# A new block order and a larger weight ring in a decoder layer on eight cores

**Trace summary.** How to read it: one execution, slowest core, us unless ns; L and a number is a source line. 1 busy time by engine, 2 the same in 40 slices (tenths; PEclk the granted TensorE clock), 3 DMA queues, 4 the chain that set the end, 5 groups by cost and what they waited for, 6 DMA issues and landing times.

```text
span 289.3 us, 7469 instructions; the slowest of 8 cores (278.8 to 289.3 us)
## 1 busy us (share of the span) xinstructions
PE 246.2 (85%) x3225; PEld 192.1 (66%) x3225; DVE 165.5 (57%) x353; ACT 112.0 (39%) x173; POOL 40.9 (14%) x21
## 2 busy tenths in 40 slices
PE   6899999999789798797979689897988778898580
PEld 2688888887567676685768653397866667777360
DVE  1529902495963883887387330645556556655845
ACT  3446310044543480745347500213344334443720
POOL 0659832000030311303030000000000000000000
PEclk9799999999899999999999999979999999999877
DMA  6999999968443553826356299999999999999101
GB/s 152 306 332 318 330 342 322 331 208 280 156 145 93 200 186 108 272 66 246 89 204 175 92 315 296 319 187 403 314 317 339 326 338 332 310 321 416 58 2 36
DMA packets 20167, 69.33 MB, mean 240 GB/s; under 512 B 2273, under 2 KB 2529, under 8 KB 20135
## 3 DMA queue, kind: packets, MB, share of 16 engines
q1 hardware_dynamic: 20135, 68.86, 73.8%
HBM read 68.58 MB, written 0.26 MB: 238 GB/s over the span
## 4 chain that ended last, share of the span: by engine, by line
PE 53%; DVE 13%; ACT 10%; issue 9%; DMA 9%; POOL 2%; POOLq 1%; DVEq 0%; SPq 0%; ACTq 0%
PE ps L714 52%; DMA ring<-w_stream_in 9%; POOL ring_lo L322 2%; DVE sb_t L578 2%; ACT w_hi L338 2%; PE ps L851 1%; DVE sb_z L557 1%; DVE sb_t L581 1%; DVE ring_lo L651 1%; ACT sb_t L400 1%; ACT sb_t L396 1%; ACT sb_t L398 1%; ACT k_parts L382 1%; POOLq L199 1%; ACT sb_t L402 1%
## 5 line engine op out<-in xcount | busy, mean ns | idle before, releaser
L714 PE MATMUL ps<-x1T,ring 128*64 128x64 f32 (+1 forms) x1408 | 49.7, 228 | 9.6 <-issue 8.6
L714 PEld LDWEIGHTS ps<-x1T,ring 128*64 128x64 f32 x1408 | 46.1, 141 | 16.5 <-issue 16.5
L322 POOL TENSOR_TENSOR ring_lo<-ring,w_hi 128x1024 fp32r<-128x1024 f32 x16 | 39.4, 2472 | 106.2 <-ACT w_hi L338 97.8
L338 ACT ACTIVATE w_hi<-ring 128x1024 fp32r<-128x1024 f32 x37 | 38.6, 1050 | 17.2 <-DMA ring<-w_stream_in 17.1
L714 PE MATMUL ps<-x_hi,w_hi 128*128 128x512 f32 x72 | 28.8, 400 | 9.9 <-POOL ring_lo L322 9.9
L651 DVE TENSOR_TENSOR ring_lo<-ring,w_hi 128x1024 fp32r<-128x1024 f32 x22 | 26.8, 1224 | 14.7 <-ACT w_hi L338 14.7
L714 PE MATMUL ps<-own,ring 128*64 128x66 f32 x768 | 27.1, 227 | 2.1 <-DVE q_low_sel L524 2.1
L714 PEld LDWEIGHTS ps<-own,ring 128*64 128x64 f32 x768 | 25.0, 140 | 5.6 <-issue 5.6
L714 PE MATMUL ps<-x_lo,w_hi 128*128 128x512 f32 x72 | 28.1, 390 | 0.0
L714 PE MATMUL ps<-w_hi,a_parts 128*128 128x512 f32 x44 | 20.9, 475 | 5.4 <-DVE ring_lo L651 3.4
L714 PE MATMUL ps<-x_hi,ring_lo 128*128 128x512 f32 x64 | 25.0, 390 | 0.0
(11 more groups left out here) (110 smaller groups left out, 316.4 us busy)
## 6 DMA issues: line engine op xcount, KB each, us to landing
ring<-w_stream_in SPq DMA_DIRECT2D x122, 512.0 KB, 12.3
x_raw<-xT_in SPq DMA_DIRECT2D x8, 256.0 KB, 10.6
ring<-w_stream_in SPq DMA_DIRECT2D x2, 256.0 KB, 5.7
vb_row<-rows_in SPq DMA_DIRECT2D x1, 512.0 KB, 9.8
ln_rows<-rows_in SPq DMA_DIRECT2D x2, 256.0 KB, 14.5
own<-x_own_in SPq DMA_DIRECT2D x1, 264.0 KB, 14.9
x_tokens<-x_rows_in SPq DMA_DIRECT2D x1, 264.0 KB
out_dram<-y SPq DMA_DIRECT2D x2, 128.0 KB, 2.3
```

What stands on the lines that cost most here:

```text
L322: nc.gpsimd.tensor_tensor(ring_lo[:, n % RING, :], ring[:, n % RING, :], plain(w_hi[:, j % HI_SLOTS, :]), ALU.subtract).then_inc(lo_ready, 1)
L338: nc.scalar.activation(w_hi[:, j % HI_SLOTS, :], ring[:, n % RING, :], ACT.Copy).then_inc(hi_ready, 1)
L714: return nc.tensor.matmul(out_, lhs, rhs, start=start, stop=stop, skip_group_check=True)
```

**Timings so far.**

| what | value |
| --- | --- |
| time, median of 3 runs | 301.13 us (289.64 to 302.95) |
| the profiled execution | 291.07 us |
| its span on the slowest core | 289.3 us |
| TensorE busy (PE) | 246.2 us, 85% |
| VectorE busy (DVE) | 165.5 us, 57% |
| ScalarE busy (ACT) | 112.0 us, 39% |
| GpSimd busy (POOL) | 40.9 us, 14% |
| read from HBM | 68.58 MB, 238 GB/s over the span |

**Computes.**

```python
def reference(x, ...):                       # x: (1, 512, 1024) float32
    h = x @ w_in + b_in
    q_sb, k_sb, v_sb, q_fx, k_fx, v_fx, f_logit, g_sb, g_fx = split(h)
    o_sb = stick_breaking_attention(q_sb, k_sb, v_sb)      # 8 heads of 64
    o_fx = forgetting_attention(q_fx, k_fx, v_fx, cumsum(log_sigmoid(f_logit)))  # 8 heads of 64
    merged = sigmoid(g_sb) * (o_sb @ w_proj_sb) + sigmoid(g_fx) * (o_fx @ w_proj_fox)
    x = layer_norm(ALPHA * x + merged @ w_out)
    u_gate, u_val = split(x @ w_up)                        # 2816 columns each
    a = gelu(causal_depthwise_conv(u_gate, w_conv, b_conv)) * u_val
    return layer_norm(ALPHA * x + a @ w_down)
```

**Patch.** The order of the blocks in the stream is new: the projection of unit u stands in unit u + 3, behind the keys, and the last three stand behind the units. Each projection now has its two PSUM banks to itself (those of the scores, or 0 and 1 for unit 6) and is read out by VectorE into mg, where the units of a branch are added up. The gates are applied at the end. ScalarE copies the high parts of three key blocks ahead of the units, and after each forgetting unit those of the two units that follow the next one; its parts of the next unit's keys now stand inside the stick-breaking chain. VectorE reads the query of the next unit inside the unit before. The ring has 22 slots; from block 65 on, eight more are used, in the memory of x, and from block 75 on two more, in that of sb_r and fx_p. A load is issued only once the block four ahead of it in the stream has landed. There are four high buffers in place of six. Tiles of the LayerNorm part move to other places in memory, and x_tokens and ln_rows are loaded at other points of the stream.

```diff
+PROJ_LAG = 3
+ORDER = [("value", k) for k in range(KB)] + [("forget", 0)]
+for _u in range(UNITS):
+    ORDER += [("query", _u), ("key", _u)] + ([("proj", _u - PROJ_LAG)] if _u >= PROJ_LAG else [])
+    ORDER += [("gate", 2 * _u), ("gate", 2 * _u + 1)]
+ORDER += [("proj", _u) for _u in range(UNITS - PROJ_LAG, UNITS)]
+ORDER += [("out", k) for k in range(KB)]
+N_OF = {block: n for n, block in enumerate(ORDER)}
...
-RING = 20
-HI_SLOTS = 6
+RING = 22
+IN_FLIGHT = 4
+X_SLOTS, H_SLOTS = 8, 2
+SLOTS = RING + X_SLOTS + H_SLOTS
+N_X = n_key(UNITS - 1) + 1 + RING
+N_H = N_X + X_SLOTS + 2
+def places():
+    queue, held, count = list(range(RING)), {}, {}
+    slots, prior, rounds = [], [], []
+    for n in range(N_BLOCKS):
+        if n == N_X:
+            queue = list(range(RING, RING + X_SLOTS)) + queue
+        if n == N_H:
+            queue = list(range(RING + X_SLOTS, SLOTS)) + queue
+        slot = queue.pop(0)
+        queue.append(slot)
+        slots.append(slot)
+        prior.append(held.get(slot))
+        rounds.append(count.get(slot, 0))
+        held[slot], count[slot] = n, count.get(slot, 0) + 1
+    return slots, prior, rounds
+SLOT, PRIOR, ROUND = places()
+HI_SLOTS = 4
...
+def proj_bank(u):
+    return 0 if u == UNITS - 2 else SCORE_BANK
...
+                if PRIOR[n] is not None:
+                    used(sp, PRIOR[n])
+                elif SLOT[n] >= RING + X_SLOTS:
+                    sp.wait_ge(turned, UNITS)
+                elif SLOT[n] >= RING:
+                    used(sp, n_key(UNITS - 1))
                 if n >= RING:
-                    used(sp, n - RING)
-                sp.dma_start(ring[:, n % RING, :], w_stream[n, :, :]).then_inc(raw_in[n % RING], 16)
+                    arrived(sp, n - IN_FLIGHT)
+                sp.dma_start(raw(n), w_stream[n, :, :]).then_inc(raw_in[SLOT[n]], 16)
...
+            for u in range(3):
+                high(n_key(u))
...
+            def key_parts(u):
                 used(act, n_key(u))
                 for e in range(2):
                     own_rows = rows_of(e)
                     nc.scalar.activation(k_parts[own_rows, e, :], bank((u + 1) % 2)[own_rows, :], ACT.Identity,
                                          bias=col[own_rows, COL_K + u:COL_K + u + 1]).then_inc(k_high, 1)
-                for e in range(2 if u % 2 == 1 else 0):
+            def key_sums(u):
+                for e in range(2):
                     act.wait_ge(k_high, 2 * u + e + 1)
                     nc.scalar.activation(k_sums[rows_of(e), e, :], plain(k_parts[rows_of(e), e, :]), ACT.Copy).then_inc(k_again, 1)
-                if u > 0:
-                    turned_copy(u - 1)
-                if 1 < u + 1 < UNITS:
-                    high(n_key(u + 1))
+            for u in range(UNITS):
+                p = u // 2
                 if u % 2 == 0:
+                    key_parts(u)
+                    if u > 0:
+                        turned_copy(u - 1)
                     act.wait_ge(sb_masked, p + 1)
                     if p > 0:
@@ -398,14 +481,20 @@
                     nc.scalar.activation(sb_t[0:NQ], sb_t[0:NQ], ACT.Exp, scale=-1.0).then_inc(sb_exped, 1)
                     act.wait_ge(sb_exped, p + 1)
                     nc.scalar.activation(sb_t[0:NQ], sb_t[0:NQ], ACT.Ln, bias=1.0).then_inc(sb_lned, 1)
+                    key_parts(u + 1)
                     act.wait_ge(sb_logged, p + 1)
                     nc.scalar.activation(sb_t[0:NQ], sb_t[0:NQ], ACT.Exp).then_inc(sb_weighed, 1)
+                    key_sums(u + 1)
+                    turned_copy(u)
                 else:
                     for e in range(2):
                         act.wait_ge(fx_maxed, 2 * p + e + 1)
                         nc.scalar.activation(fx_p[0:NQ, e, :], fx_p[0:NQ, e, :], ACT.Exp, bias=fx_nmax[0:NQ, e:e + 1],
                                              scale=-1.0, accum_out=fx_sum[0:NQ, e:e + 1]).then_inc(fx_exped, 1)
+                    for v in (u + 2, u + 3):
+                        if v < UNITS:
+                            high(n_key(v))
...
-                            nc.vector.tensor_copy(q_high[place, e, :], q_t[rows_of(e), :]).then_inc(q_doubled, 1)
+                            nc.vector.tensor_scalar(q_high[place, e, :], job_place(j, rows_of(e)),
+                                                    col[rows_of(e), COL_Q + index:COL_Q + index + 1], HEAD_DIM ** -0.5,
+                                                    ALU.add, ALU.mult).then_inc(q_doubled, 1)
+                    dve.wait_ge(q_whole, index + 1)
...
+            def read_proj(u):
+                for g in range(2):
+                    if g == 0:
+                        dve.wait_ge(proj_half, u + 1)
+                    else:
+                        used(dve, n_proj(u))
+                    place, fresh = mg[:, u % 2, 4 * g:4 * g + 4, :], four(proj_bank(u) + g)
+                    if u < 2:
+                        nc.vector.tensor_copy(place, fresh).then_inc(proj_read, 1)
+                    else:
+                        dve.wait_ge(proj_read, 2 * (u - 2) + g + 1)
+                        nc.vector.tensor_tensor(place, place, fresh, ALU.add).then_inc(proj_read, 1)
...
-                read_job("query", u)
                 if u == 0:
+                    read_job("query", 0)
...
+                if u >= PROJ_LAG:
+                    read_proj(u - PROJ_LAG)
...
+                    read_job("query", u + 1)
...
+            read_proj(UNITS - 2)
             turned_copy(UNITS - 1)
-            read_job("mix", UNITS - 1)
             dve.wait_ge(gated, 1)
-            for b, g in ((0, 0), (0, 1), (1, 0), (1, 1)):
+            for branch in range(2):
+                dve.wait_ge(proj_read, 2 * (UNITS - 1 - branch))
+                nc.vector.tensor_tensor(mg[:, branch], mg[:, branch], gT[:, KB * branch:KB * (branch + 1), :],
+                                        ALU.mult).then_inc(mg_done, 1)
+                if branch == 0:
+                    read_job("mix", UNITS - 1)
+            dve.wait_ge(mg_done, 2)
+            nc.vector.tensor_tensor(mg[:, 0], mg[:, 0], mg[:, 1], ALU.add).then_inc(mg_done, 1)
+            dve.wait_ge(mg_done, 3)
+            for g in range(2):
                 if g == 0:
-                    dve.wait_ge(proj_done, b + 1)
-                else:
-                    used(dve, N_PROJ + PAIRS * (b + 1) - 1)
-                nc.vector.tensor_tensor(mg[:, g, b], four(PROJ_BANKS[g][b]), gT[:, KB * b + 4 * g:KB * b + 4 * g + 4, :],
-                                        ALU.mult).then_inc(mg_done, 1)
-                if b == 0:
-                    continue
-                dve.wait_ge(mg_done, 3 + g)
-                nc.vector.tensor_tensor(mT[:, 4 * g:4 * g + 4, :], mg[:, g, 0], mg[:, g, 1], ALU.add).then_inc(merged, 1)
-            used(dve, n_key(UNITS - 1))
+                    dve.wait_ge(proj_half, UNITS)
+                else:
+                    used(dve, n_proj(UNITS - 1))
+                ds = slice(4 * g, 4 * g + 4)
+                nc.vector.tensor_tensor(mg[:, 1, ds, :], four(proj_bank(UNITS - 1) + g), gT[:, KB + 4 * g:KB + 4 * g + 4, :],
+                                        ALU.mult).then_inc(last_gated, 1)
+                dve.wait_ge(last_gated, g + 1)
+                nc.vector.tensor_tensor(mT[:, ds, :], mg[:, 0, ds, :], mg[:, 1, ds, :], ALU.add).then_inc(merged, 1)
...
                 pe.wait_ge(job_read, JOB["query", u] + 1)
+                if u >= PROJ_LAG:
+                    pe.wait_ge(proj_read, 2 * (u - PROJ_LAG + 1))
...
+            def scores_read(u):
+                if u % 2 == 0:
+                    pe.wait_ge(sb_masked, u // 2 + 1)
+                else:
+                    pe.wait_ge(fx_maxed, u + 1)
+            def project(u):
+                n, b = n_proj(u), u // 2 + PAIRS * (u % 2)
+                if u == UNITS - 2:
+                    pe.wait_ge(k_ready, 2 * UNITS)
+                elif u == UNITS - 1:
+                    pe.wait_ge(proj_read, 2 * (UNITS - 2))
+                else:
+                    scores_read(min(u + PROJ_LAG - 1, UNITS - 1))
                 arrived(pe, n)
-                pe.wait_ge(job_read, JOB["mix", 2 * (b % PAIRS) + b // PAIRS] + 1)
-                for d in range(4):
-                    c = P * (4 * g + d)
-                    last = block_product(four(PROJ_BANKS[g][b // PAIRS])[:, d, :], ring[:, n % RING, c:c + P], oT[:, b, :],
-                                   b % PAIRS == 0 and d == 0, b % PAIRS == PAIRS - 1)
-                if g == 1:
-                    last.then_inc(block_done, 1)
-                elif b % PAIRS == PAIRS - 1:
-                    last.then_inc(proj_done, 1)
+                pe.wait_ge(job_read, JOB["mix", u] + 1)
+                for g in range(2):
+                    for d in range(4):
+                        c = P * (4 * g + d)
+                        last = block_product(four(proj_bank(u) + g)[:, d, :], raw(n)[:, c:c + P], oT[:, b, :], d == 0, True)
```

(81 more changed lines are left out.)

35 lines of the change are left out of this document (17 added, 18 removed).

**Forecast.** Bounds: TensorE in the attention units, idling 9.9 us for GpSimd's low halves, and the weight stream in the feed-forward part. 289.3 - 9 - 11 + 1 = 270 us of span, 1.8 us more as whole execution: 271 us, between 263 and 281.

**After the run.** The kernel now needs 6.3% less time.

The changed kernel takes 272.33 us in the median of 4 runs (269.3 to 289.38), the kernel before 295.38 us in the median of 4 (289.42 to 302.95). Each median holds executions that ran 11 to 20 us longer for a lower clock on part of the chip; without them the ratio is 0.9371 with a 95% interval of 0.9217 to 0.9525, some 18 us of 290. The profiled execution took 273.01 us, with a span of 271.2 us on its slowest core.

A forecast was written before the change was run, and what follows sets the result against it.

The forecast's parts named there:

- 9 us from the attention stage: Attention units through to the out products: 9 us gained, as less work is left to cover the last softmax.
- 10 us net from the feed-forward part: Feed-forward part: 11 us gained by running at TensorE's pace, less 1 us for two high buffers fewer.
- The key blocks: Attention units: preparing key blocks two and three units ahead removes nearly all of TensorE's 9.9 us wait for GpSimd.
- The projections: Five of eight, about 1.05 us each, move into the units: same TensorE work, shorter stretch behind the last softmax.
- the two waits that the prediction put down to the stretch behind the softmax: Behind the last softmax: TensorE waited 1.05 and 1.38 us, in a stretch the moved projections would shorten.
- The feed-forward part: Weight stream bounds it; twelve more slots, some 1.6 us of stream each, remove 9.6 us idle and about 1.5 us other waits.
- The two high buffers: Last down products: two high buffers fewer may cost 1 us.
- The rival of 292 us: Scores wait for VectorE, chain grows 1.5 us in eight units, stream still bounds feed-forward: 292 us; slower by over 2%: 0.02.

The follow-up runs named there:

- the order alone: Kernel before with the change's order of ScalarE, VectorE and GpSimd, four high buffers, moved tiles and loads; ring 20, twelve in flight, projections behind units: 284.3 us, ratio 0.9807.

**Why the prediction was right in its time and wrong in part of its reasons.**

The forecast was 271 us, between 263 and 281; the kernel took 272.33 us. Its sum took 9 us from the attention stage and 10 us net from the feed-forward part. Measured as means of eight cores, units and projections went from 111.4 to 101.0 us (10.4 us) and the feed-forward part from 91.4 to 83.6 us (7.8 us). So the one was 1.4 us more than allowed and the other 2.2 us less, and that the sum came within 2 us owes something to the two errors. The main cause of the 18 us is these two stages together. TensorE is full in the units. In the feed-forward part it no longer stands idle for want of instructions (9.8 us before, 2.2 us after), because loads are held to four in flight, and the ten extra slots let the weights land early enough to use that time.

**The key blocks: necessary, but not sufficient.** The prediction said that preparing the key blocks earlier removes nearly all of the 9.9 us of waits for GpSimd. It does, and with the copies put back to one unit ahead the units took 110.7 us in place of 101.0. But it treated a removed wait as gained time. On the kernel before, the early copies alone gave 1% (ratio 0.991): the waits for GpSimd turned into 8.9 us of waits for VectorE's reading of the query. With that reading moved too, they turned into 6.2 us for the key parts and 1.7 us for ScalarE's weights (ratio 0.990). Only the whole new order, with the key parts inside the stick-breaking chain, brought the units with all projections behind them to 103.2 us, and 284.3 us in all (ratio 0.981). The step that fails is the reading of the largest wait as the limit: with its 9.9 us removed, the next chains left 2.6 and then 2.7 us to be gained.

**The projections: more than a shorter tail.** They were forecast to be the same work elsewhere, with the stretch behind the last softmax shorter. With all eight behind the units the kernel took 277.78 us: units and projections 3.4 us longer, out products and LayerNorm 1.5 us longer. Behind the units the projections met waits of 1.48 and 0.90 us for TensorE's own instructions on core 0 and a merge 2.78 us late. One of the two waits that the prediction put down to the stretch behind the softmax, 1.38 us, was also such a wait for instructions. The 9 us allowed for this stage were 10.4; 3.6 us of short waits are left behind the softmax on core 0.

**The feed-forward part: a bound that was right, an idle time that was misread.** The prediction took full DMA engines and 9.6 us of idle before the up products to mean that TensorE starved for weights, and let the slots remove that idle time. This step failed. Counted in the trace before, the use of every block of the up stage ended at least 4.5 us after its landing on seven of eight cores (2.8 us on the eighth), and one block's use takes about 1.2 us, so the weights were there. The idle time came with TensorE's own instructions: 38 gaps of 1.45 us mean between 190 and 240 us, each of which ends at the same place in a block of 256 instructions, nearly all 2.2 to 3.0 us after a 16 KB read of the instruction queue began. With twelve loads in flight in place of four, and the weights landing at the same times, this idle was 8.6 us against 2.2 and the kernel took 277.56 us. The prediction named the limit of four only as what might leave the stream the bound; it removes most of the gaps.

That the weight stream bounds this part was right, but by a small margin. On every core of the kernel before ScalarE waited 1.8 to 4.6 us for landings among the last eight down blocks, and the stage ended 7.9 to 10.4 us after the last landing. The limit of four alone cut the gaps from 9.8 to 2.7 us and gained nothing (ratio 1.002): TensorE caught up with the weights, and the stage still ended 8.3 to 11.1 us after the last landing. With the weights early but twelve loads in flight the stage took 89.2 us, 2.2 us less than before, and now TensorE with its gaps was the bound: the stage ended 15.9 to 22.0 us after the last landing. So the limit alone is worth nothing to this part and the early weights alone 2 to 3 us (89.2 against 91.4 us before and 92.1 with the order alone), and both together 7.8 us. Without the ten extra slots the changed kernel took 277.62 us, with its last block at 255.2 us in place of 246.0 on core 0; with both taken out it took 279.21 us. Why the gaps also grow, at four loads in flight, when only the slots (5.8 us), the projections (4.8) or the key copies (5.2) are put back stays open. The reads of instructions began later there as well, 82, 90 and 85 instructions before they were needed, where the six cores at full clock in the change had 97.

**The two high buffers** were put at 1 us among the last down products. The wait for their low halves went from 3.4 us to 4.1 us as a mean of the cores, with the extra slots' blocks counted, so less than 0.7 us of the term shows. The buffers, the two more slots of the ring itself and the moved tiles and loads were not tried by themselves.

**The other side, and a loss that was not in the sum.** The rival of 292 us had the scores wait until VectorE had read a projection, and the units' chain grow. No wait for such a reading appears, and the units became shorter on every core (100.9 to 101.6 us). What neither side had was a lower clock. The granted clock on cores 6 and 7 of the profiled execution was 0.81 from 180 us to about 250, between the levels of 1.2 and 2.4 GHz, but for 3.4 us at 0.5 on core 6, and TensorE was busy without a break on both between 190 and 240 us. The feed-forward part of core 6 took 88.8 us, where the six cores at full clock took 80.9 to 83.4, 82.4 on average; by these six the part gained 9.0 us, nearer to the 10 that were forecast. The slowest core at full clock spanned 266.8 us and core 6 271.2, so about 4 us of this profile are that clock. In the execution of 269.3 us no core was so held.

**What to carry to other kernels.**

A removed wait is worth what the next chain leaves of it: before counting it, look how far behind the next two stand, and expect to have to move several things at once. Idle time without a releaser beside full DMA engines need not be late data: compare landed with used blocks first, and number the engine's instructions to see whether the idle times end at a fixed spacing. Then look at the end of the stage by itself, as the data can be early through most of it and still set its end. If data is ahead, try fewer transfers in flight; that costs one wait a load, and pays only if the stream has lead enough for TensorE to go faster.

**What the runs showed of the hardware that was not expected.**

- TensorE gets its instructions by 16 KB reads on the same DMA engines as the weights, one for 256 instructions, and can run dry. All 581 of its idle times over 0.2 us without a releaser, behind 130 us in eleven profiles of eight cores, end at the same place in a block of 256.
- The depth of the weight queue changes how long it waits. With four 512 KB loads in flight, landing took 6.5 us and the unexplained idle was 2.2 us; with twelve, landing took 17.6 us on core 0 and the idle was 8.6 us, at nearly the same rate (323 and 327 GB/s on core 0 between 190 and 240 us). The reads of instructions lasted 1.1 us in both, but began 97 instructions ahead with four (six cores at full clock) and 56 with twelve. The depth is not all of it: three other kernels with four in flight had 4.8 to 5.8 us of this idle.
- A clock between the two levels: 0.81 of 2.4 GHz for cores 6 and 7, while the cores of the same die beside them stood at 1.00.

```profile
core 5: 265.0 us, clock 0.968
core 6: 271.2 us, clock 0.923
```

Stretch 220 to 240 us, first of core 5, then of core 6 of the changed kernel:

```profile
220.00:240.00 20.00, 19.03 (x438) 16.01 (x436) 11.73 (x30) 8.22 (x17) 0.00 (x0) 1.00 0.96 319
```

```profile
220.00:240.00 20.00, 20.00 (x386) 16.80 (x386) 12.95 (x31) 8.59 (x17) 0.00 (x0) 0.81 0.97 311
```

Core 5 issued 438 matmuls there and core 6, without a break, 386. The Trainium skill, page "TensorE: Matmul & The Clock Gate", section "Seeing it yourself", names a peak-current limiter that grants 13/16, which is 0.8125. The trace agrees with that figure. The page has it take the whole die; here two cores of a die had it and two had not, and the measurement decides.
